# Sums of 28 modulation units: from TensorE to GpSimd, products from GpSimd to VectorE

## What was changed

For each later unit VectorE now multiplies by the conditioning vector and adds, in nine instructions of 128 x 256, as it did already for some of the first eight. GpSimd sums over the partitions with one `partition_all_reduce`, which leaves every sum in all partitions. At the next point VectorE picks each partition's own value with the identity matrix as mask, and adds the bias. The matmuls against ones are gone. The buffer of a unit is now free for the unit after the next when GpSimd's sum is done, and was so when VectorE's was.

```diff
             for n in range(len(later)):
-                pool.wait_ge(ada_in[n % 2], 16 * (n // 2 + 1))
-                x = ada[n % 2]
-                pool.tensor_tensor(x[:], x[:], k.cond[:, :, 0:1].broadcast_to([P, KB, ADA_COLS]), ALU.mult).then_inc(ada_mul, 1)
+                pool.wait_ge(ada_mul[n % 2], (KB + 1) * (n // 2 + 1))
+                if n >= SUMS:
+                    pool.wait_ge(ada_mod, UNIT_B * (n - SUMS + 1))
+                pool.partition_all_reduce(ada_sum[n % SUMS][:], ada[n % 2][:, 0], P, ReduceOp.add).then_inc(ada_red, 1)
...
             def sum_unit(i, at):
                 if (i, at) in points:
                     n = points.index((i, at))
-                    dve.wait_ge(ada_mul, n + 1)
-                    if n >= SUMS:
-                        dve.wait_ge(ada_turned, n - SUMS + 1)
-                    dve.tensor_reduce(ada_sum[n % SUMS][:], ada[n % 2][:].rearrange("p k n -> p n k"), axis=AX_X,
-                                      op=ALU.add).then_inc(ada_red, 1)
+                    dve.wait_ge(ada_in[n % 2], 16 * (n // 2 + 1))
+                    multiply_sum(ada[n % 2], ada_mul[n % 2], (KB + 1) * (n // 2))
+                    if n:
+                        own_values(n - 1)
+
+            def own_values(n):
+
+                dve.wait_ge(ada_red, n + 1)
+                for b in range(UNIT_B):
+                    x, at = ada_sum[n % SUMS][:, b * P:(b + 1) * P], later[n] * UNIT_B + b
+                    dve.tensor_tensor_reduce(x, x, k.ident[:], 1.0, k.vec[:, at:at + 1], ALU.mult, ALU.add,
+                                             k.mod[:, at:at + 1]).then_inc(ada_mod, 1)
+
+            def multiply_sum(x, done, base):
+
                 for kk in range(KB):
                     dst, scale = x[:, kk % 2], k.cond[:, kk, 0:1]
                     if kk < 2:
-                        dve.tensor_scalar(dst, dst, scale, None, ALU.mult).then_inc(first_mul[u], 1)
+                        dve.tensor_scalar(dst, dst, scale, None, ALU.mult).then_inc(done, 1)
                     else:
-                        dve.wait_ge(first_mul[u], kk - 1)
-                        dve.scalar_tensor_tensor(out=dst, in0=x[:, kk], scalar=scale, in1=dst, op0=ALU.mult,
-                                                 op1=ALU.add).then_inc(first_mul[u], 1)
-                dve.wait_ge(first_mul[u], KB)
-                dve.tensor_tensor(x[:, 0], x[:, 0], x[:, 1], ALU.add).then_inc(first_mul[u], 1)
+                        dve.wait_ge(done, base + kk - 1)
+                        dve.scalar_tensor_tensor(out=dst, in0=x[:, kk], scalar=scale, in1=dst, op0=ALU.mult, op1=ALU.add).then_inc(done, 1)
+                dve.wait_ge(done, base + KB)
+                dve.tensor_tensor(x[:, 0], x[:, 0], x[:, 1], ALU.add).then_inc(done, 1)
...
-            def turn_mods(i):
-                pe.wait_ge(mod_ready, 1 + sum(1 for n in units[:i] if n))
-                for n in units[i]:
-                    pe.wait_ge(ada_red, n + 1)
-                    for b in range(UNIT_B):
-                        col = first_cols + 2 * (n * UNIT_B + b)
-                        mm = pe.matmul(mod_bank[:, col:col + 2], ada_sum[n % SUMS][:, b * P:(b + 1) * P], k.ones[:], start=True, stop=True)
-                    mm.then_inc(ada_turned, 1)
...
-            def add_turned(i):
-                if units[i]:
-                    n = units[i]
-                    dve.wait_ge(ada_turned, n[-1] + 1)
-                    add_mods(later[n[0]] * UNIT_B, len(n) * UNIT_B, first_cols + 2 * UNIT_B * n[0])
```

More of the change, by code:

```diff
@@ L19 @@
 ALU = mybir.AluOpType
+ReduceOp = bass.bass_isa.ReduceOp
 ACT = mybir.ActivationFunctionType
@@ L668, in first_ffn_and_projections @@
     ada_in = [sem(f"ada_in{s}") for s in range(2)]
-    ada_mul, ada_red, ada_turned = sem("ada_mul"), sem("ada_red"), sem("ada_turned")
+    ada_mul, ada_red, ada_mod = [sem(f"ada_mul{s}") for s in range(2)], sem("ada_red"), sem("ada_mod")
     up_ready = [sem(f"up_ready{b}") for b in range(GROUP)]
@@ L678, in first_ffn_and_projections @@
     points = [(i, at) for i in range(ROUNDS - 1) for at in "ABC"][1:len(later) + 1]
-    units = [[n for n, (j, _) in enumerate(points) if j == i] for i in range(ROUNDS)]
-    assert len(points) == len(later) and not units[ROUNDS - 1]
+    assert len(points) == len(later) and points[-1][0] < ROUNDS - 1
     UP_ORDER = [[(b, t) for b in range(GROUP) for t in range(NSP)] for _ in range(ROUNDS)]
@@ L690, in first_ffn_and_projections @@
     UNIT_B = ADA_COLS // P
-    first_cols = 2 * ADA_FIRST * UNIT_B
     post_banks, pre_banks = (7, 0, 6, 4), (2, 7, 5, 7)
@@ L792, in _ @@
                 unit_behind(i, "C")
-            sp.wait_ge(ada_red, len(later))
-            sp.wait_ge(ada_turned, len(later))
+            sp.wait_ge(ada_mod, UNIT_B * len(later))
             sp.dma_start(gkv_raw[:], d["w_gkv"]).then_inc(gkv_in, 16)
@@ L915, in _ @@
                         up(i, b, t)
-                    if i and j == 1:
-                        turn_mods(i - 1)
                 for b in range(GROUP):
@@ L1370, in sum_unit @@
                     n = points.index((i, at))
-                    dve.wait_ge(ada_mul, n + 1)
-                    if n >= SUMS:
-                        dve.wait_ge(ada_turned, n - SUMS + 1)
-                    dve.tensor_reduce(ada_sum[n % SUMS][:], ada[n % 2][:].rearrange("p k n -> p n k"), axis=AX_X,
-                                      op=ALU.add).then_inc(ada_red, 1)
+                    dve.wait_ge(ada_in[n % 2], 16 * (n // 2 + 1))
[9 more added lines that the diff above has]
+            def multiply_sum(x, done, base):
+                for kk in range(KB):
+                    dst, scale = x[:, kk % 2], k.cond[:, kk, 0:1]
+                    if kk < 2:
+                        dve.tensor_scalar(dst, dst, scale, None, ALU.mult).then_inc(done, 1)
+                    else:
+                        dve.wait_ge(done, base + kk - 1)
+                        dve.scalar_tensor_tensor(out=dst, in0=x[:, kk], scalar=scale, in1=dst, op0=ALU.mult, op1=ALU.add).then_inc(done, 1)
+                dve.wait_ge(done, base + KB)
+                dve.tensor_tensor(x[:, 0], x[:, 0], x[:, 1], ALU.add).then_inc(done, 1)
             dve.memset(k.eps[:], EPS).then_inc(eps_ready, 1)
@@ L1380, in first_unit @@
                 dve.wait_ge(first_in[u], 16)
[L1381 to L1384, removed]
-                        dve.tensor_scalar(dst, dst, scale, None, ALU.mult).then_inc(first_mul[u], 1)
-                    else:
-                        dve.wait_ge(first_mul[u], kk - 1)
-                        dve.scalar_tensor_tensor(out=dst, in0=x[:, kk], scalar=scale, in1=dst, op0=ALU.mult,
-                                                 op1=ALU.add).then_inc(first_mul[u], 1)
-                dve.wait_ge(first_mul[u], KB)
-                dve.tensor_tensor(x[:, 0], x[:, 0], x[:, 1], ALU.add).then_inc(first_mul[u], 1)
+                multiply_sum(ada_first[u], first_mul[u], 0)
             dve.wait_ge(cond_ready, 1)
@@ L1402, in _ @@
             dve.wait_ge(vec_in, 16)
+            dve.wait_ge(consts_in, 32)
             add_mods(0, ADA_FIRST * UNIT_B, 0)
@@ L1466, in _ @@
                 sum_unit(i, "C")
-                if i:
-                    add_turned(i - 1)
             def neg_abs(gates):
@@ L1509, in _ @@
             hidden(i, 0, 1)
-            add_turned(i - 1)
-            dve.wait_ge(mod_ready, 1 + sum(1 for n in units if n))
+            own_values(len(later) - 1)
+            dve.wait_ge(ada_mod, UNIT_B * len(later))
             for j in range(3):
```

## What the kernel has to compute

```python
def ada_modulation(cond, w_ada, b_ada):
    m = jax.nn.silu(cond) @ w_ada + b_ada
    return m.reshape(cond.shape[0], N_MOD, D_MODEL)

def trunk_layer(x, mod, w, mixer_fn):
    def modulated(x, i):
        return rmsnorm(x, w['norm_pre'][i]) * (1 + mod[:, 3 * i + 1, None]) + mod[:, 3 * i, None]
    def residual(x, out, i, weight):
        return x + weight * mod[:, 3 * i + 2, None] * rmsnorm(out, w['norm_post'][i])
    x = residual(x, swiglu(modulated(x, 0), w['ffn_w1'][0], w['ffn_w3'][0], w['ffn_w2'][0]), 0, 0.5)
    mix, ctx_tensors = mixer_fn(modulated(x, 1))
    x = residual(x, mix, 1, 1.0)
    x = residual(x, swiglu(modulated(x, 2), w['ffn_w1'][1], w['ffn_w3'][1], w['ffn_w2'][1]), 2, 0.5)
    return x, ctx_tensors
```

## The kernel as it stood

| | before |
|---|---|
| time, median of 3 runs | 1276.58 us (1276.15 to 1276.6) |
| the profiled execution, time | 1270.4 us |
| its span on the slowest core, core 0 | 1268.6 us |
| spans of the 8 cores | 1243.6 to 1268.6 us |
| granted TensorE clock, core 0 / the other cores | 0.952 / 0.955 to 0.979 |
| busy on core 0: TensorE, VectorE, ScalarE, GpSimd | 1172.8, 729.6, 388.9, 219.6 us |
| TensorE busy from 150 to 750 us | 600.0 of 600 us |

### Its profile

The page is one execution under the profiler, slowest core; times in us unless marked ns, Lnnn a source line. Parts: engine busy times, 40 slices in busy tenths (PEclk is TensorE's granted clock), DMA queues, the critical chain, the costliest instruction groups (busy, mean ns, idle before and its releaser), DMA issues. The chain is left out here.

```text
span 1268.6 us, 14876 instructions; the slowest of 8 cores (1243.6 to 1268.6 us)
## 1 busy us (share of the span) xinstructions
PE 1172.8 (92%) x6116; PEld 1016.6 (80%) x6116; DVE 729.6 (58%) x895; ACT 388.9 (31%) x629; POOL 219.6 (17%) x105
## 2 busy tenths in 40 slices
PE   2369999999999999999999999979999799799996
PEld 2358888888888888888888887869997687699996
DVE  6893644446463727373645543389446675777872
ACT  2443010211212111111111111254354345766761
POOL 5250020212111120203021200045025420000000
PEclk9987888899999999999999999999988899999998
DMA  9812320324242422223141300520252030657860
GB/s 283 286 33 67 102 97 23 110 67 133 67 133 67 129 71 100 100 72 127 38 162 34 133 1 1 170 68 1 88 165 83 2 114 9 224 167 247 273 211 23
DMA packets 31702, 135.78 MB, mean 107 GB/s; under 512 B 4241, under 2 KB 6463, under 8 KB 25747
## 3 DMA queue, kind: packets, MB, share of 16 engines
q1 hardware_dynamic: 31635, 134.84, 32.7%
HBM read 133.68 MB, written 1.14 MB: 106 GB/s over the span
## 5 line engine op out<-in xcount | busy, mean ns | idle before, releaser
L215 PE MATMUL banks<-h_hi,f_hi 128*128 128x512 f32 (+1 forms) x720 | 286.8, 398 | 16.2 <-DVE f_act L1425 11.4
L216 PE MATMUL banks<-h_lo,f_hi 128*128 128x512 f32 (+1 forms) x720 | 284.8, 396 | 0.0
L217 PE MATMUL banks<-h_hi,f_lo 128*128 128x512 f32 (+1 forms) x720 | 284.7, 395 | 0.0
L1313 POOL TENSOR_TENSOR ada<-ada,cond 128x2048 f32<-128x2048 f32 x28 | 102.2, 3653 | 532.4 <-DMA ada<-w_ada 532.4
L1425 DVE TENSOR_TENSOR f_act<-banks,f_act 128x512 f32<-128x512 f32 x44 | 30.4, 691 | 263.8 <-ACT f_act L1130 263.8
L215 PEld LDWEIGHTS banks<-h_hi,f_hi 128*128 128x128 f32 x720 | 141.2, 196 | 44.5 <-issue 12.2
L217 PEld LDWEIGHTS banks<-h_hi,f_lo 128*128 128x128 f32 x720 | 141.1, 196 | 28.1
L216 PEld LDWEIGHTS banks<-h_lo,f_hi 128*128 128x128 f32 x720 | 141.2, 196 | 27.6
L215 PE MATMUL banks<-f_hid_hi,f_hi 128*128 128x512 f32 x352 | 140.3, 399 | 2.3 <-DVE acc L1438 1.8
L1130 ACT ACTIVATE f_act<-banks 128x512 f32<-128x512 f32 x44 | 26.3, 598 | 376.2 <-PE banks L217 376.2
L1438 DVE TENSOR_TENSOR acc<-banks,acc 128x512 f32<-128x512 f32 x160 | 108.4, 689 | 55.8 <-PE banks L217 55.8
(11 more groups left out here) (276 smaller groups left out, 1797.6 us busy)
## 6 DMA issues: line engine op xcount, KB each, us to landing
f_raw<-ffn SPq DMA_DIRECT2D x66, 512.0 KB, 4.6
ada<-w_ada SPq DMA_DIRECT2D x28, 1024.0 KB, 6.1
last_raw<-ffn SPq DMA_DIRECT2D x44, 512.0 KB, 5.1
last_raw<-ffn_down SPq DMA_DIRECT2D x16, 704.0 KB, 6.7
ada_first<-w_ada SPq DMA_DIRECT2D x8, 1024.0 KB, 19.9
pw_raw<-w_pw SPq DMA_DIRECT2D x12, 512.0 KB, 4.9
acc<-x SPq DMA_DIRECT2D x4, 1024.0 KB, 20.5
x<-x SPq DMA_DIRECT2D x4, 1024.0 KB, 13.1
```

The costliest lines, as they stand in the source:

```text
L215: pe.matmul(out, w_hi, x_hi, start=first, stop=False, **kw)
L216: pe.matmul(out, w_hi, x_lo, start=False, stop=False, **kw)
L217: return pe.matmul(out, w_lo, x_hi, start=False, stop=last, **kw)
L1313: pool.tensor_tensor(x[:], x[:], k.cond[:, :, 0:1].broadcast_to([P, KB, ADA_COLS]), ALU.mult).then_inc(ada_mul, 1)
```

## On the chip

Faster: a run takes 2.8% less time than it did.

| | before | changed |
|---|---|---|
| time, median of 10 executions each | 1276.59 us (1274.23 to 1292.07) | 1255.5 us (1236.37 to 1388.3) |
| ratio of the two | | 0.9718 (95% interval 0.9669 to 0.9766) |
| ratio in a second comparison (5 rounds, chip 1) | | 0.9853 (0.9829 to 0.9877) |
| ratio in a third (5 rounds, chip 6) | | 0.9787 (0.9699 to 0.9876) |

The change makes the kernel faster. In some executions of either kernel some cores, often one pair, run at a lower clock than the rest and set the time; the ratios leave the slowest of these out on both sides and still depend on how many of the others each side had. Like with like, the change is worth 18 us: where no core had the lower clock, the kernel before took 1254.7 and 1254.4 us (medians of 5 and 5 executions, second and third comparison) and the changed one 1236.9 and 1235.8 us (of 3 and 4).

A forecast was written before the change was run, and what follows sets the result against it. The prediction took TensorE to bound the kernel where the change acts and subtracted only its removed matmuls, 12.52 + 0.95 = 13.5 us, with VectorE's growth in idle time: 1276.6 - 13.5 = 1263.1 us, range 1257 to 1281 us.

The forecast's parts named there:

- GpSimd's sum: Sum over partitions of each later unit, priced by no row; thought to take 5 to 15 us, within 22.8 us per unit.
- TensorE sets the pace: From 150 to 750 us TensorE is busy all the time and the other engines wait for it.
- its matmuls against ones are saved in full: Removing 112 matmuls that keep TensorE busy saves 13.5 us, unless another engine begins to hold TensorE up.
- No later stage waits for anything else that the change moves: Reason for taking the full 13.5 us off the kernel's time and nothing else.
- The feared path: GpSimd's sum takes 26 us, over 22.8; each unit costs TensorE 3.2 us, 86 in all: about 1349 us. Slower overall: 0.21.
- load of code: One-time load of GpSimd's code at its first sum, which would cost only part of the gain.
- VectorE's growth: VectorE's load grows about 1 us per unit, 28 us in all, taken from its idle time before hidden tiles' products.
- the products and sums: Nine VectorE instructions per unit of about 0.48 us, some 4.2 us, replacing a reduction of 3.84 us.
- the picks: Two small VectorE picks per unit, perhaps 0.6 us in all.

The follow-up runs named there:

- second comparison: The changed kernel without any further edit, run again beside the kernel before; ratio 0.9853, 1254.7 against 1236.9 us without a lowered pair.
- third comparison: The changed kernel without any further edit, run once more beside the kernel before, with every execution's cores recorded; ratio 0.9787.

## Review

### Why the prediction was wrong

It forecast 1263.1 us, 13.5 us less, with a range from 1257 to 1281 us; the measured median was 1255.5 us, and by the ratio of 0.9718 the gain was 36 us. That the median lies only 1.5 us below the range is luck: the changed kernel's ten times run from 1236.4 to 1388.3 us, and the middle two, 1253.1 and 1257.9 us, are executions with a lowered pair.

**That TensorE sets the pace, and that its matmuls against ones are saved in full: right.** In the ten rounds behind the first, 104 of these matmuls stood, and the stretch fell from 636.2 to 624.7 us on every core whose clock was not lowered, with nothing of it lost to VectorE or GpSimd. With the sum over partitions moved to GpSimd but its products left there, the same 11.5 us appeared on the best cores. That is 0.11 us for a matmul, 12.4 us for all 112; the forecast had 13.5, their busy time, and the difference is small.

**"No later stage waits for anything else that the change moves": this step failed.** The forecast counted only what the change takes off TensorE, and saw GpSimd's products as work in idle time. The first two of the 28 stood at 81 us, in the first norm, next to four tensor_scalar of VectorE that TensorE's third up product waits for through a chain of small steps. Together they took 7.96 us in place of 1.37 us, and TensorE waited 9.9 us in place of 3.3. Removing GpSimd's products alone, with TensorE's matmuls left in, made the kernel faster (ratio 0.9925) and the stretch before round 1's first addition 7.5 us shorter; holding just the first two back by one wait in the kernel before gave 7.0 us; giving just these two back to GpSimd in the changed kernel lengthened the stretch again by 6.9 us, with the wait at 9.8 us. So this is the second part of the gain, 6.6 us, and by estimate 0.9 us more comes with it: in the first 6 us behind the longer wait TensorE's granted clock was 0.51 in the mean, and behind the shorter one 0.72 (core 3). The page of the kernel before had the wait, 11.4 us in all for VectorE's product of a hidden tile (f_act), in the row of TensorE's first line:

```profile
L215 PE MATMUL banks<-h_hi,f_hi 128*128 128x512 f32 (+1 forms) x720 | 286.8, 398 | 16.2 <-DVE f_act L1425 11.4
```

The forecast did not ask what ran beside it.

**The clock of the base was not priced: the second failure, and the larger in numbers.** The two slowest cores of the kernel before had a granted clock of 0.952 and 0.955 and the others 0.971 to 0.979. From 120 to 240 us they ran at 0.81 with TensorE busy all the time, and got through 463 matmuls against 540 or 541. This makes their spans 14 to 25 us longer than the others'. The forecast started from a time that holds this and subtracted only work. In the first comparison the changed kernel had five executions without any such pair, 1236.4 to 1238.2 us. In another comparison, with the records of all cores for each execution of both kernels, the pair came and went with either kernel: before 1254.4 us without and 1270.5 us with it, changed 1235.8 us without and 1255.7 or 1257.2 us with it. Of the 36 us first measured, the work and the wait account for 18. That the other 18 are executions with lowered cores on the side of the kernel before is argued, not shown: nine of its ten times there were 1274 to 1279 us, and they have no records by core. One pair alone made 1270 us; times of 1275.8, 1276.5 and 1278.3 us in the later comparisons had four to six cores lowered. With both parts of the work counted, but the clock left as it was, the forecast would have been 1276.6 - 12.4 - 6.6 = 1257.6 us, so it is the clock that puts the gain of the ratio far outside.

**The main cause of the outcome**, then, is the work taken off two places on TensorE's path: 112 matmuls (12.4 us) and a wait of 6.6 us that GpSimd's products caused through VectorE, 19.0 us together, of which 18 us is measured in time where the clocks are even (1254.7 to 1236.9 us). The rest of the 36 us by the ratio is put, by the argument above, to the clock of the cores that set the kernel's time before. In the profiles' mean spans 15 to 19 us arrive, while up to the end of the rounds they are 20 us ahead: the stage behind the rounds took 422.8 us before and 423.5 to 427.5 us in the three profiles after. Its granted clock differs from core to core and from profile to profile (0.942 in the mean before, 0.938 in each of the three after), and TensorE's waits in it are nearly the same on core 3, so I put this to the clock; no run isolated it.

**GpSimd's sum was taken for 5 to 15 us and takes 1.82 us.** It erred to the safe side. The feared path, over 22.8 us for a sum, was far off. Its first call took 1.81 us like the others, so no load of code shows there. VectorE's growth was forecast at 1 us per unit and is 1.05 us (3.5 + 1.4 us in place of 3.85 us), but by luck: the products and sums take 3.5 us where 4.2 were forecast, and the picks 1.4 us where 0.6 were.

**Still open:** what lowers the clock of a pair of cores for some 160 us, and what makes the stage behind the rounds longer. In the first comparison nine of ten executions before had times of 1274 to 1279 us, which fit lowered cores, while five of the twelve recorded ones after had all cores even; in that other comparison it came with both kernels. It was not separated whether the change makes it rarer. The level is the 0.81 of the windows. On core 1 before, TensorE waited 9.8 us, ran at 0.50 and then at 1.00 until about 102 us, and was at 0.81 from there to about 263 us; on core 5 after, it waited 3.2 us and was at 0.81 from about 97 to 258 us. It was busy all through both stretches, as it was on the cores that stayed at 1.00. The Trainium skill's page "TensorE: Matmul & The Clock Gate", section "Seeing it yourself", tells of a peak-current limit that takes a whole die to 13/16 of the clock once three of its cores run dense matmuls. The level agrees (13/16 is 0.81); the extent does not, as in the profile before two cores of the four of a die were at 0.81 and the other two, as busy, at 1.00.

### What to carry to other kernels

An engine off the critical path can still cost time by when it runs: before pricing an edit, look at every engine's instructions of the same kind for ones that last several times their usual time (0.4 and 3.7 us in one group here), and at what runs beside them. One wait that moved two GpSimd products by 23 us gave 7 us, over a third of the 18 us that the whole change is worth; they held VectorE up in their new place too, where nothing waited for it. And where the slowest core has a lower granted clock than the others, compare cores of equal clock first, since the time of the slowest one holds two things that do not move together.

### What the runs showed of the hardware

- partition_all_reduce of GpSimd over 128 x 256 f32 takes 1.81 to 1.83 us, 28 times out of 28. Its first call, at 135.8 us on core 3, took 1.81 us too.
- A matmul of 128 x 128 against 128 x 2 in f32 among rounded ones costs TensorE 11.5 / 104 = 0.11 us, though its own row says 0.25 us.
- VectorE's tensor_scalar of 128 x 256 takes 0.40 us alone and 3.70 us when it starts behind the start of a GpSimd product of 128 x 2048 (3.65 us); its tensor_tensor of 128 x 512 with two inputs in SBUF takes 0.69 us alone and 3.54 us in that place.
- After a wait of 9.9 us TensorE's granted clock was 0.51 in the mean of the next 6 us, and after 3.3 us it was 0.72 (core 3 of before and of after).
- VectorE's pick of 128 x 128 takes 0.34 us when it starts ahead of GpSimd's sum of the next unit and 1.17 us when it starts behind, as in the timeline of core 3 after:

```profile
404.91 0.34 DVE L1368 CUSTOM_DVE_ANT_0 ada_sum<-ada_sum,ident,vec 128x128 f32<-128x128 f32 x1
405.18 1.17 DVE L1368 CUSTOM_DVE_ANT_0 ada_sum<-ada_sum,ident,vec 128x128 f32<-128x128 f32 x1
```
```profile
405.08 1.82 POOL L1300 PARTITION_ALL_REDUCE ada_sum<-ada  x1 [6.38 <-DVE ada L1381]
```
